# One hybrid decoder step: reordering VectorE's side work inside the merge-gate stage, and moving one buffer

## The diff under test

Inside a step, `weight_sums` for the next step moves from place 1 to place 2, and the high and low parts follow at place 3 and later. The three scores move from places 0, 1, 2 to places 0, 0, 1 (in step 0 to 3, 4, 5). The low parts of the second pass's token blocks move to place 5 of step 7 and places 0, 1, 2 of step 8. `weigh` moves from places 0 and 3 to 0 and 5, and TensorE's `values` from places 3 and 6 to places 1 and 3, half a step to a step later. SyncE sends the new probabilities through DRAM in step 9, behind the weights' load, where it did so in step 8. `gm0` is allocated first, so it lies over the tile `sums` where it lay over the output staging; VectorE's wait for all gate stores at the end of the stage is dropped, and SyncE's wait for them moves behind the gate loads of blocks 4 to 7.

```diff
-    READY_AT = {2: (0, 1), 3: (2, 3), 4: (4,), 5: (5,), 6: (6,)}
+    READY_AT = {3: (0, 1, 2), 4: (3, 4), 5: (5,), 6: (6,)}
+    SCORES_AT, FIRST_SCORES_AT = {0: (0, 1), 1: (2,)}, {3: (0,), 4: (1,), 5: (2,)}
...
                             for i in range(1, NP):
-                                if i == 4:
+                                if i == 5:
                                     gate_weights(GP + 1, range(3))
...
+                        if s == GP + 1:
                             sp.wait_ge(p_ready, 2)
                             sp.dma_start(pnew_dram.rearrange("b h g -> (b h) g"), pcn[:, :]).then_inc(pn_moved, 16)
                             sp.wait_ge(pn_moved, 16)
                             sp.dma_start(pn[:, :], pnew_dram.rearrange("b h g -> b (h g)")).then_inc(pn_moved, 16)
-                        if s == GP + 1:
                             sp.wait_ge(g_done, NP * GP)
                             load_weights(0)
-                        for b in {GP + 1: (2,), GP + 2: (3,), GP + 3: (4, 5), GP + 4: (6, 7)}.get(s, ()):
+                        for b in {GP + 2: (2, 3), GP + 3: (4, 5), GP + 4: (6, 7)}.get(s, ()):
                             values(b)
...
+                    gates(0, range(4, KT))
                     for i in range(4):
                         sp.wait_ge(g_stored[i], 16 * GS)
-                    gates(0, range(4, KT))
...
-                            if s < NS and i < GROUPS:
-                                score(s, i)
+                            for g in (SCORES_AT if s else FIRST_SCORES_AT).get(i, ()) if s < NS else ():
+                                score(s, g)
...
-                            if i == 1 and s + 1 < GS:
+                            if s == GP and i < 3:
+                                token_lo(1, 3 + i)
+                            if i == 2 and s + 1 < GS:
                                 weight_sums(s + 1)
...
-                            if s == GP - 1 and i == 3:
+                            if s == GP - 1 and i == 5:
                                 token_lo(1, 1)
-                            if s == GP - 1 and i == 5:
-                                token_lo(1, 3)
-                            if s == GP and i in (0, 2):
-                                token_lo(1, 4 + i // 2)
...
-                            if s == GP + 1 and i == 3:
+                            if s == GP + 1 and i == 5:
                                 weigh(0)
-                            if GP + 2 <= s < GP + 5 and i in (0, 3):
-                                weigh(2 * (s - GP - 2) + i // 3 + 1)
+                            if GP + 2 <= s < GP + 5 and i in (0, 5):
+                                weigh(2 * (s - GP - 2) + i // 5 + 1)
...
-                    for i in range(4):
-                        dve.wait_ge(g_stored[i], 16 * GS)
...
-                            if s == GP + 1 and i == 6:
-                                values(0)
-                            if GP + 2 <= s < GP + 5 and i in (3, 6):
-                                values(2 * (s - GP - 2) + (i - 3) // 3 + 1)
-                            if s == GP + 5 and i == 3:
-                                values(NS - 1)
+                            if GP + 2 <= s < GP + 6 and i in (1, 3):
+                                values(2 * (s - GP - 2) + i // 2)
...
+        gm = [sb("gm0", [P, 2, CS])]
         gate_b = sb("gate_b", [P, D])
         xl = [sb(f"xl{i}", [P, D]) for i in range(NT)]
-        gm = [sb("gm0", [P, 2, CS])]
```

More of the change, by code:

```diff
@@ L777, in stage @@
                                 chained(nc.vector.tensor_tensor(a_new, a_new, new[:, 2 * HE:], ALU.add))
-                            if s == GP + 5 and i == 2:
+                            if s == GP + 5 and i == 3:
                                 dve.wait_ge(pv_used, NS)
@@ L790, in stage @@
                                 dve.wait_ge(aTs_ready, 1)
-                            if s == GS - 2 and i == 2:
+                            if s == GS - 2 and i == 3:
                                 for n in range(2):
@@ L794, in stage @@
                                     group_diff(nc, ol[n][:, :, :], cw[:, n], chained, ol_diff)
-                            if s == GS - 2 and i == 3:
+                            if s == GS - 2 and i == 5:
                                 dve.wait_ge(ol_exp, 1)
@@ L811, in stage @@
                                 if i == 4:
+                                    weights_lo(2)
+                                if i == 5:
                                     attention_lo()
-                                if i >= 5:
-                                    weights_lo(i - 3)
-                    for i in range(4):
-                        dve.wait_ge(g_stored[i], 16 * GS)
+                                if i == 6:
+                                    weights_lo(3)
                 m["vector"](dve, stage)
@@ L904, in stage @@
                                 token_hi(0, 5)
[L905 to L909, removed]
+                            if s == GP - 1 and i in (4, 6):
+                                token_hi(1, i // 2 * 2 - 3)
+                            if s == GP and i in (0, 1):
                                 token_hi(1, 4 + i)
@@ L928, in stage @@
                                 if i == 4:
+                                    weights_hi(2)
                                     attention_hi()
-                                    weights_hi(2)
                                 if i == 6:
```

## What the kernel has to compute

```python
h = rms_norm(x, norm_g) * (1 + scale) + shift
q, k, v, z_a, u_b, z_b, g_a, g_b = split(h @ w_in)
# sample tokens: scores against stored keys, softmax, weighted sum of stored values
s = einsum('bshe,bsjhe->bshj', q, kg); p = exp(s - lse); o = einsum('bshj,bsjhe->bshe', p, vg)
ya = (a * silu(z_a)) @ w_a_out
yb = (pool * silu(z_b)) @ w_b_out
m = sigmoid(g_a) * ya + sigmoid(g_b) * yb
y = x + gate * (m @ w_out)
```

## The kernel as it stood

| what | value |
|---|---|
| median of three runs | 2177.1 us |
| profiled execution, its own time | 2172.97 us |
| its span in the trace | 2170.9 us |
| TensorE busy | 2087.0 us, 96% of the span |
| VectorE busy | 1089.5 us, 50% |
| ScalarE busy | 686.3 us, 32% |
| gate products, first to last matmul start | 1397.0 to 1783.1 us |

### Profiler output for the unedited kernel

One profiled execution on the slowest core, in us unless ns is written; L12 is line 12 of the kernel. 1 busy time (PEld: TensorE's weight loads), 2 busy tenths in 40 slices (PEclk: granted clock), 3 DMA queues, 4 the chain that ended last, 5 costly groups with the idle time before them and its releaser, 6 DMA issues.

```text
span 2170.9 us, 38698 instructions
## 1 busy us (share of the span) xinstructions
PE 2087.0 (96%) x13575; PEld 1982.2 (91%) x13575; DVE 1089.5 (50%) x2691; ACT 686.3 (32%) x2276; POOL 337.1 (16%) x453
## 2 busy tenths in 40 slices
PE   5999999999999999999999999989988988999999
PEld 3889999999999999999999999989987988998887
DVE  3543333334444344443423345487767767666664
ACT  4633333333333333333362111333342342111010
POOL 2222112111111111111104565000000000000000
PEclk9999999999999999999999999999998999999999
DMA  9755676655555645555236554678965476544432
GB/s 348 249 177 180 222 222 196 199 191 164 184 173 178 198 146 175 168 167 167 85 108 194 171 194 163 200 186 206 230 210 149 123 218 190 191 147 142 147 128 61
DMA packets 292924, 387.96 MB, mean 179 GB/s; under 512 B 26212, under 2 KB 251828, under 8 KB 291341
## 3 DMA queue, kind: packets, MB, share of 16 engines
q1 hardware_dynamic: 237945, 343.48, 50.3%
q10 hardware_dynamic: 54812, 42.33, 6.8%
HBM read 277.54 MB, written 196.40 MB: 218 GB/s over the span
## 4 chain that ended last, share of the span: by engine, by line
PE 77%; DVE 9%; DMA 6%; ACT 2%; issue 2%; SPq 2%; POOL 1%; ACTq 0%; DVEq 0%
PE a_pp L1109 13%; PE a_pp L1107 12%; PE a_pp L1108 12%; DMA w<-in_w_in_dram 5%; PE pp L1109 3%; PE pp L1107 3%; PE pp L1108 3%; PE c_py L1107 3%; PE c_py L1109 3%; PE c_py L1108 3%; PE c_pa L1108 2%; PE c_pa L1109 2%; PE c_pa L1107 2%; PE po L1948 2%; DVE aL L665 1%
## 5 line engine op out<-in xcount | busy, mean ns | idle before, releaser
L1107 PE MATMUL a_pp<-a_wH,hH 128*128 128x384 f32 x1520 | 528.1, 347 | 5.8 <-DVE qkv L1749 5.2
L1109 PE MATMUL a_pp<-a_wH,hL 128*128 128x384 f32 x1520 | 515.4, 339 | 0.0
L1108 PE MATMUL a_pp<-a_wL,hH 128*128 128x384 f32 x1520 | 513.5, 338 | 0.0
L1738 DVE TENSOR_SCALAR a_ms<-a_ss 128x2 f32<-128x2 f32 (+1 forms) x204 | 34.5, 169 | 522.7 <-ACT a_junk L1627 522.5
L1107 PEld LDWEIGHTS a_pp<-a_wH,hH 128*128 128x128 f32 x1520 | 286.5, 188 | 9.7 <-ACT qkv L1633 4.4
L1107 PE MATMUL g_bank<-hH,aH 128*128 128x258 f32 x896 | 262.5, 293 | 28.2 <-DVE out L685 14.1
L1108 PEld LDWEIGHTS a_pp<-a_wL,hH 128*128 128x128 f32 x1520 | 286.9, 189 | 0.0
L1109 PEld LDWEIGHTS a_pp<-a_wH,hL 128*128 128x128 f32 x1520 | 285.8, 188 | 0.0
L1627 ACT ACTIVATE a_junk<-a_pp 128x128 f32<-128x128 f32 x384 | 106.7, 278 | 542.8 <-PE a_pp L1109 536.6
L1535 POOL TENSOR_TENSOR a_rs<-a_ms,a_mhalf 128x2 f32<-128x2 f32 (+1 forms) x204 | 140.9, 691 | 839.4 <-DVE a_ms L1738 839.4
L1108 PE MATMUL g_bank<-hL,aH 128*128 128x258 f32 x896 | 258.8, 289 | 0.0
(11 more groups left out here) (290 smaller groups left out, 3937.5 us busy)
## 6 DMA issues: line engine op xcount, KB each, us to landing
out_dram<-in_state_kv_w_dram SPq DMA_DIRECT2D x64, 1023.5 KB, 5.6
qkv_dram<-qkv SPq DMA_DIRECT2D x192, 192.0 KB, 2.1
qkv_in<-qkv_dram SPq DMA_DIRECT2D x192, 192.0 KB, 2.6
a_wst<-in_w_in_dram SPq DMA_DIRECT2D x38, 512.0 KB, 7.1
gl<-gT_dram SPq DMA_DIRECT2D x64, 264.0 KB, 3.9
gT_dram<-out ACTq DMA_DIRECT2D x64, 257.0 KB, 6.5
w<-in_w_in_dram SPq DMA_DIRECT2D x64, 256.0 KB, 6.9
out_dram<-in_state_kv_w_dram SPq DMA_DIRECT2D x8, 2044.0 KB, 12.0
```

Of the source, the lines that this page charges most:

```text
L1107: nc.tensor.matmul(out, sH, mH, start=(i == 0), stop=False)
L1108: nc.tensor.matmul(out, sH, mL, start=False, stop=False)
L1109: last = nc.tensor.matmul(out, sL, mH, start=False, stop=(i == len(terms) - 1))
L1738: nc.vector.tensor_scalar(ms[0:rows, s % 2, :], ss[0:rows, s % 2, :], 1.0 / E, EPS, ALU.mult, ALU.add).then_inc(meaned, 1)
```

## On the chip

The kernel now needs 1.3% less time.

The changed kernel takes 2147.55 us (median of four, 2146.22 to 2147.76) against 2176.81 us before: 0.9866 of the time, 95% interval 0.9849 to 0.9883. The profiled executions have spans of 2145.2 and 2170.9 us, 25.7 us apart.

A forecast was written before the change was run, and what follows sets the result against it. TensorE was taken to set the gate stage's pace, now and then held up by VectorE, which frees its banks. Terms summed to 28 us, counted as 22 for moved work: 2155 us, 2140 to 2170 in 8 of 10 cases.

The forecast's parts named there:

- 12 us for the weight sums: Gate stage: sums one place later give their DMA 2.8 us more in eleven steps, taking 12 us off TensorE.
- Scores, 4 us: Step 0 of the gate stage: scores no longer stand ahead of the token block's low part, worth some 4 us.
- Values, 4 us: Gate stage: later sample values take away up to 5.3 us of waits, counted as 4 us.
- steps 8 and 9, 5 us: Steps 8 and 9: spread low parts and weights loaded ahead of the probabilities' trip should give back 5 us.
- The store wait, 3 us: Gate stage's end: without VectorE's 5.0 us wait for stores, the combining part starts perhaps 3 us earlier.
- the clock of 0.86 in steps 8 and 9: Steps 8 and 9: TensorE manages only 131 and 130 matmuls in 24 us, at a clock of 0.86.
- The other side: VectorE, busier behind place 2, reads products 3 and 4 2 us late in fifteen steps: about 2190 us; slower 0.06.

## Looking back

### Why the prediction was right, and which terms were not

The prediction said 2155 us, 2140 to 2170, faster with 0.86. The kernel took 2147.55 us: 29.3 us faster where 22 were forecast. The direction, the stage and the kind of cause were right. Several terms were not, and that their sum came near is in part luck: the largest term measured nothing by itself, and the scores' effect beyond step 0 and the clock, which gave much of the gain, had no price.

**The main cause, as measured.** What made the kernel faster is the new order of side work in VectorE's queue, and through it in SyncE's: the sample tokens' scores and weight sums, and the sample values with the probabilities' trip. With both groups put back, and the rest of the change kept, the kernel took 2167.77 us, 0.9990 of the time before (interval 0.9976 to 1.0005), against 2147.55 us and 0.9866 with the whole change: 20 us by the times and 27 us by the ratios are theirs. Put back one by one they cost 8.0 us (scores and sums, 2155.5 us) and 6.2 us (values, 2153.71 us). That they cost more together than one by one is plain only in steps 9 and 10, 11.6 us together against 5.6 us for the values and 2.0 us gained for the order; in all fifteen gaps it is 20.7 against 19.3 us.

**The step that failed: 12 us for the weight sums.** The prediction argued that the sums' DMA gets one product's time, 2.8 us, more. With the sums alone put back to place 1 the kernel took 2146.27 us, as fast as the whole change. TensorE then waited 9.1 us for product 2's reader again, but 11.1 us less at product 3's reader, the probabilities and the attention rows: on balance the move shifted stalls and took none away. VectorE's 40.9 us of waiting fell to 10.9, and with the sums put back still only to 15.7: it is enough that the third score comes out from behind the sums. That score lets SyncE load the third keys, and behind these stand the copy of old state and the next weights. With the sums at place 1 and only that score moved back behind them, the wait was 44.0 us where it was 15.7, and step 7 took 28.1 us where it took 22.4. The wait was read as a transfer that wants one product's time more; it was a ring, in which the last weight block took 9.3 us and more to land (5.7 to 7.5 us with the score ahead), the sums waited for it, and the low parts that free the next block's buffer waited for the sums. The Trainium skill (Perfetto Trace Analysis, "DMA Instruction — HWDGE (DVE, Sync)") says that the DMA engines of trn2 do not themselves wait on semaphores and shows that wait in the issuing sequencer. The trace agrees: before, the copy and the four weight loads of step 4 appear on SyncE only from 1506.62 us on, behind the keys at 1505.77.

**Scores, 4 us.** Right for step 0 (4.4 us in the trace), but blind to what the third score held up in later steps: with scores and sums put back the kernel is 9.2 us slower than with the sums alone put back.

**Values, 4 us; steps 8 and 9, 5 us.** The values with the trip were worth 6.2 us alone. With them put back TensorE waited 4.0 us again for the weighed values, so that term was rightly read. Weights loaded ahead of the probabilities are issued 17.4 us behind the start of step 8 instead of 29.4, VectorE's wait of 6.7 us for them in step 9 is gone, and step 9 gained 5.8 us; how much of this is theirs and how much the later values' was not run apart. Step 8 did not gain; it lost 3.2 us, as TensorE now waits 5.6 us for the probabilities. That the spread low parts give anything is not shown. They were not run alone; with them and the removed store wait left in, the kernel was only 4 us faster than before, which is not clear of noise.

**The store wait, 3 us.** Mis-sized: behind the last step the traces before and after differ by 4.1 us, and with the wait, the buffer and SyncE's wait put back the kernel took 5.9 us more there (2154.88 us in time). The four banks that were to cushion it fill while VectorE stands, and TensorE then waited 6.1 us for the low parts of the output weights.

**The clock was left out of the sum.** The prediction named the clock of 0.86 in steps 8 and 9, but added up waits and gave the clock no price of its own. The gate steps shrank by 12.0 us of idle time and by 11.3 us of busy time for the same matmuls; by estimate some 10 of the 11.3 are the clock, as TensorE was busy at 0.50 for 32.0 us before and 11.6 us after. The granted clock before, from the end of a step-8 stall:

```profile
1593.00:1596.00 3.00, 1.74 (x15) 1.53 (x13) 2.88 (x5) 1.07 (x3) 0.00 (x0) 1.00 1.01 385
1596.00:1599.00 3.00, 0.00 (x0) 0.00 (x0) 3.00 (x3) 2.28 (x5) 0.00 (x0) 0.85 0.73 269
1599.00:1602.00 3.00, 2.75 (x13) 2.78 (x14) 3.00 (x6) 0.45 (x1) 0.00 (x0) 0.50 0.18 59
1602.00:1605.00 3.00, 3.00 (x16) 3.00 (x16) 2.28 (x8) 2.27 (x5) 0.00 (x0) 0.52 0.26 88
1605.00:1608.00 3.00, 3.00 (x27) 3.00 (x27) 1.39 (x3) 2.63 (x5) 0.00 (x0) 1.00 0.00 0
```

After 4.5 us without a matmul TensorE ran at half clock and started 29 matmuls in 5.75 us of busy time, which at 27 in 3 us would have taken 3.2: the stall cost 2.5 us more than it lasted. The Trainium skill (TensorE: Matmul & The Clock Gate, "What's actually happening") gives two levels, 1.2 GHz after idling and 2.4 GHz when busy; the clock of 0.50 and 1.00 in these rows agrees. Here a sum of waits alone leaves those 10 us out.

**The other side.** The way to a slower kernel was that VectorE, fuller behind place 2, would read products 3 and 4 late in every step by 2 us. (Fifteen times 2 us on 2177 is 2207; the 2190 us given for it holds only with the other 16 us of gains taken off.) It did not happen: TensorE waited for these readers 6.2 us in all, and had waited 5.9 us for product 4's before. The fuller place did cost something, 4.7 us at the attention rows as step 15 begins and 5.6 us at the probabilities, where the kernel with the sums put back waited 2.3 and 1.5 us.

**Left open.** Whether the sums at place 2 would have been enough with the scores at their old places was not tried. It is a rival: in the code a score stands ahead of the sums of the same place, so that move alone would also have brought the third score out from behind the sums. Neither the spread token blocks, nor the weights ahead of the probabilities' trip, nor the moves in steps 13 to 15 were tried alone.

### What to carry to other kernels

When an engine waits for a DMA, look first at when the transfer was issued, what released it, and what went out just ahead of it. A small piece of side work that lets other transfers go belongs ahead of the wait for the next load: behind it, one score of 1.4 us raised the wait for the weights from 15.7 to 44.0 us. Be wary of a side result's round trip in a queue that feeds the main loop: VectorE waited 6.7 us for weights that stood behind one. Price a TensorE stall by its length and by the matmuls that run at half clock after it.

### What the runs showed of the hardware

- Short stalls lowered the clock at some places and not at others. Before, the stretches of 3 us after a 4.5 us stall show a granted clock of 0.50 and 0.52; a 2.2 us stall at 1567 us was followed by 0.80 and 0.64, a 2.7 us stall at 1446 to 1449 us by 1.00. The length of a stall alone did not tell its price.
- The same 256 KB weight block took a median of 8.2 us to land when it was issued right behind a 508 KB copy and the keys (1495 to 1548 us, before), and 5.3 us in the same stretch after, where the copy goes out some 5 us ahead of the first block.
